# One inference step of a diffusion trunk on eight cores: a new order of loads before the first feed-forward unit, and one projection of the prompt's keys

### Which function is being tuned?

```python
D_MODEL, D_FF, N_MOD = 2048, 5632, 9
m = jax.nn.silu(cvec) @ w_ada + b_ada            # adaln: nine vectors shift, scale, gate, ...

def swiglu_sublayer(x, g, w_gate, w_up, w_down, shift, scale, gate):
    h = rms_norm(x, g) * (1 + scale) + shift
    f = (jax.nn.silu(h @ w_gate) * (h @ w_up)) @ w_down
    return x + 0.5 * gate * f

def mixer_inputs(x, g, w_in, shift, scale):
    h = rms_norm(x, g) * (1 + scale) + shift
    p = h @ w_in
    q, k, v, u, vg = jnp.split(p, ...)           # k is used in the attention and is an output (state_k)
    ...
# layer: FFN 1, mixer (attention | gMLP), FFN 2; then the final norm
# outputs: y_prompt, y_sample, state_k, state_v (the prompt's keys and values)
```

### What was edited?

The modulation slabs become half as wide (128 columns, 144 slabs in place of 72), with six in flight up to the first unit and three afterwards. TensorE takes modulation slab k first and x slab k after it, for k below 16, with the sums of squares spread between them. Unit 0 of F1S is started after sixteen of the half slabs, and the other sixteen that its input needs are taken at marks 7, 9 and 11 of it; coefficients and h are made in groups of 4, 4, 4, 2 and 2 feature chunks for all three tiles (`MOD1`). The gate's slabs are woven in from mark 24, the remaining 96 from mark 150, and downs begin after nine units (`lead` 9, with more activation buffers). The x staging buffers move to the space of the down weights, whose first loads wait for the last x slab. In the prompt's mixer inputs the keys are projected once, by tokens (`kc` for half of them, `kt` for the rest), evicted as f32 to the buffers from which they are stored, and transposed from there (`kx`); these buffers, 16 in place of 8, lie in the space of the prompt's x, which is stored to DRAM ahead (`xp_out`).

The diff, cut to its core:

```diff
-ADA = [x for k in range(8) for x in (8 + k, k)] + list(range(16, 72))
+ADA = [x for k in range(16) for x in (16 + k, k)] + list(range(32, 144))
+
+ADA_AT = [a % 6 if a < 32 else a % 3 for a in range(144)]
+ADA_PREV = [max([b for b in range(a) if ADA_AT[b] == ADA_AT[a]], default=None) for a in range(144)]
+
+MOD1 = [(0, 4), (4, 8), (8, 12), (12, 14), (14, 16)]
 
...
+        if kind == "kc":
+            ev.parts = []
+            for b in range(8):
+                part = Group()
+                part.i, part.kind, part.si, part.ts, part.ob, part.stprev = (ev.i, b), "kt", b // 4, b % 4, b, None
+                part.st = "act" if b % 2 == 0 else "dve"
+                ev.parts.append(part)
+                g.stores.append(part)
+                free[b] = [("mx_ev_" + part.st, (part.i, "st"))]
+            g.nst = 8
+            out.append(ev)
+            return ev
         if kind == "kb":
...
-        if kind in ("q", "v", "ck"):
+        if kind in ("q", "v", "ck", "kx"):
...
-            ev.ob = g.nst % 8
-            ev.stprev = g.stores[-8] if g.nst >= 8 else None
+            ev.ob = g.nst % 16
+            ev.stprev = g.stores[-16] if g.nst >= 16 else None
...
-    for t in g.tiles_all:
-        add("kb", tile=t)
-    if not g.isS:
-        for si in range(4):
-            for ts in range(g.nts):
+    if g.isS:
+        for t in g.tiles_all:
+            add("kb", tile=t)
+        out[-1].last_of_slab = True
+    else:
+
+        add("kc")
+        for c in range(4):
+            add("kx", cc=c)
+        for si in (2, 3):
+            for ts in range(4):
                 ev = add("kt", si=si, ts=ts)
             ev.last_of_slab = True
-    else:
-        out[-1].last_of_slab = True
+        for c in range(4, 8):
+            add("kx", cc=c)
...
+        self.stage = [f32(kb, 2048) for kb in (WD0, WD0 + 8, G1 + 12)]
+        self.sq4 = [b16(H0 + 32 + 4 * k, 2048).rearrange("p (r t) -> p r t", r=4) for k in range(2)]
...
-        self.ada_slabs = [b16(G1 + 8 * k, 4096).rearrange("p (c f) -> p c f", c=16) for k in range(3)]
+        self.ada_slabs = [b16(kb, 2048).rearrange("p (c f) -> p c f", c=16) for kb in (G1, G1 + 4, G1 + 8, G1 + 20, A0, A0 + 4)]
...
-        self.F1S = self.ffn("f1s", 1, self.sh, G0, A0, (self.w1g, self.w1u, self.w1d), 1, "silu", 3)
+        self.F1S = self.ffn("f1s", 1, self.sh, G0, A0, (self.w1g, self.w1u, self.w1d), 1, "silu", 9)
+        self.F1S.actb += [b16(G1 + 12 + 2 * k, 1024).rearrange("p (fc t) -> p fc t", fc=2) for k in range(6)]
...
-        g.ost = [f32(H0 + k, 256) for k in range(8)]
+        g.ost = [f32(H0 + k, 256) for k in range(16)]
...
                 e.wait_ge(S("x_tr"), (ts - 3, 3))
             e.h.dma_start(out=self.stage[ts % 3], in_=self.xs[ts * 128:(ts + 1) * 128, :]).then_inc(*S("x_in%d" % (ts % 3), True).up(ts))
+            if ts == 2:
+                e.h.dma_start(out=self.gains_t, in_=self.gains.rearrange("p (k c) -> p k c", k=4)).then_inc(*S("c_small", True).up("all"))
+                e.h.dma_start(out=self.gmix_t, in_=self.gains_mix).then_inc(*S("c_small", True).up("all"))
+                e.h.dma_start(out=self.bada_t, in_=self.b_ada).then_inc(*S("c_small", True).up("all"))
...
+        F = self.F1S
         for a in range(16):
             self.pool_ada(e, a)
-        F = self.F1S
         for hc in range(2):
             self.pool_gu(e, F, 0, hc, None)
             self.pool_gu(e, F, 1, hc, None)
-        for a in range(16, 19):
+        for a in range(16, 32):
             self.pool_ada(e, a)
-        self.pool_wd(e, F, 0, None)
-
         self.pool_gu(e, F, 0, 2, None)
         self.pool_gu(e, F, 1, 2, None)
+        for a in range(32, 35):
+            self.pool_ada(e, a)
+
+        e.wait_ge(S("x_tr"), (9, 3))
+        self.pool_wd(e, F, 0, None)
         self.pool_wd(e, F, 1, None)
-        weave(self.pool_ffn(e, F, self.GS), (self.pool_ada_side(e), 1, 5.5), (self.pool_ada_rest(e), 50, 16.5))
+        weave(self.pool_ffn(e, F, self.GS), (self.pool_ada_side(e), 24, 7), (self.pool_ada_rest(e), 150, 8.25), (self.pool_win(e), 946, 40))
...
+        else:
+            done.update({0: 0, 1: 0})
...
-        if a >= 3:
-            e.wait_ge(S("ada_mm"), a - 3)
-        e.h.dma_start(out=self.ada_slabs[a % 3], in_=self.w_ada[ADA[a]].rearrange("p (c f) -> p c f", c=16)).then_inc(
-            *S("ada_in%d" % (a % 3), True).up(a))
+        if ADA_PREV[a] is not None:
+            e.wait_ge(S("ada_mm"), ADA_PREV[a])
+        e.h.dma_start(out=self.ada_slabs[ADA_AT[a]], in_=self.w_ada[ADA[a]].rearrange("p (c f) -> p c f", c=16)).then_inc(
+            *S("ada_in%d" % ADA_AT[a], True).up(a))
 
     def pool_ada_side(self, e):
-        for a in range(16, 24):
+        for a in range(32, 48):
             self.pool_ada(e, a + 3)
             yield
 
...
+    def pool_win(self, e):
+
+        S = self.S
+        last = {u % 9: u for u in range(len(self.F1S.units))}
+        for si, used in ((0, ()), (1, (3, 4)), (2, (5, 6, 7, 8))):
+            e.wait_ge(S("ada_mm"), 143)
+            if used:
+                e.wait_ge(S("fd_mm"), ("f1s", max(last[k] for k in used), 15))
             self.pool_slab(e, self.GS, si)
+            yield
...
     def pe_program(self, e):
         S = self.S
         e.wait_ge(S("c_ident", True), "all")
+
         for k in range(16):
+            self.pe_ada(e, k)
             if k < 10:
                 self.pe_x_in(e, k)
-            if k in (3, 7, 9):
-                self.pe_norm1(e, (3, 7, 9).index(k))
-            self.pe_ada(e, k)
+            if 4 <= k < 8:
+                self.pe_norm1(e, 0, [k - 4])
+            elif 9 <= k < 12:
+                self.pe_norm1(e, 1, {9: [0, 1], 10: [2], 11: [3]}[k])
+            elif 12 <= k < 14:
+                self.pe_norm1(e, 2, {12: [0, 1], 13: [2, 3]}[k])
         e.wait_ge(S("x_ev_act"), (9, 2))
         e.wait_ge(S("x_ev_dve"), (9, 3))
-        weave(self.pe_ffn(e, self.F1S), (self.pe_ada_side(e), 1, 5.5), (self.pe_ada_rest(e), 50, 16.5), (self.pe_prompt_in(e), 60, 35))
+        weave(self.pe_ffn(e, self.F1S), (self.pe_ada_early(e), 7, 2),
+              (self.pe_ada_side(e), 24, 7), (self.pe_ada_rest(e), 150, 8.25), (self.pe_prompt_in(e), 160, 30))
...
+    def pe_ada_early(self, e):
+
+        for a, b in ((16, 24), (24, 28), (28, 32)):
+            for k in range(a, b):
+                self.pe_ada(e, k)
+            yield
+
...
     def pe_ada(self, e, a):
         S = self.S
-        e.wait_ge(S("ada_in%d" % (a % 3), True), a)
+        e.wait_ge(S("ada_in%d" % ADA_AT[a], True), a)
         if a == 0:
             e.wait_ge(S("sc_t"), "all")
-        if a in (16, 24):
-
-            e.wait_ge(S("mod_ev"), (0 if a == 16 else 32, 1))
-        for cc in range(2):
-            j = 2 * ADA[a] + cc
-            for dc in range(16):
-                mm = e.h.matmul(self.bank(4)[:, 2 * j:2 * j + 2], lhsT=self.ada_slabs[a % 3][:, dc, cc * 128:(cc + 1) * 128],
-                                rhs=self.scT[:, 2 * dc:2 * dc + 2], start=dc == 0, stop=dc == 15)
+        if a in (8, 16, 24, 28, 32, 48):
+
+            e.wait_ge(S("mod_ev"), (16 + {8: 0, 16: 4, 24: 8, 28: 12, 32: 14, 48: 16}[a], 1))
+        j = ADA[a]
+        for dc in range(16):
+            mm = e.h.matmul(self.bank(4)[:, 2 * j:2 * j + 2], lhsT=self.ada_slabs[ADA_AT[a]][:, dc, :],
+                            rhs=self.scT[:, 2 * dc:2 * dc + 2], start=dc == 0, stop=dc == 15)
         mm.then_inc(*S("ada_mm").up(a))
 
     def pe_ada_side(self, e):
-        for a in range(16, 24):
+        for a in range(32, 48):
             self.pe_ada(e, a)
             yield
 
...
+            if ev.kind == "kc":
+                for dc in range(16):
+                    e.wait_ge(S("n_h"), (g.n.name, g.tiles_all[0].name, dc))
+                    for b in range(8):
+                        if dc == 0 and b % 4 == 0:
+                            e.wait_ge(S("sl_in%d" % (b // 4), True), (nm, b // 4))
+                        mm = e.h.matmul(self.bank(b, 256), lhsT=g.hsub(dc, b % 4), rhs=g.slots[b // 4][:, dc, :], start=dc == 0, stop=dc == 15)
+                mm.then_inc(*S("mx_mm").up((nm, ev.i)))
+                continue
             for name, key in ev.prev or []:
...
+            if ev.kind == "kx":
+                for ts in range(4):
+                    part = g.kparts[ev.cc // 2, ts]
+                    e.wait_ge(S("mx_ev_" + part.st), (nm, part.i, "st"))
+                    mm = e.h.transpose(self.bank(ev.bank)[:, ts * 128:(ts + 1) * 128], g.ost[part.ob][:, ev.cc % 2 * 128:(ev.cc % 2 + 1) * 128], self.ident)
+                mm.then_inc(*S("mx_mm").up((nm, ev.i)))
                 continue
...
-        run(self.act_apply(e, self.n1, self.sh[:1]))
-        weave(self.act_ffn(e, self.F1S), (self.act_apply(e, self.n1, self.sh[1:]), 0, 0.75), (self.act_prompt_in(e), 60, 35))
+        s0, s1, s2 = self.sh
+        self.act_x_in(e, 0, 4)
+        self.act_norm1(e, 0, 3, [0, 1])
+        self.act_x_in(e, 4, 6)
```

(114 more changed lines are left out.)

40 lines of the change are left out of this document (14 added, 26 removed).

### What did one profiled run look like?

How to read it: one execution, slowest core, us unless ns; L and a number is a source line. 1 busy time by engine, 2 the same in 40 slices (tenths; PEclk the granted TensorE clock), 3 DMA queues, 4 the chain that set the end, 5 groups by cost and what they waited for, 6 DMA issues and landing times.

```text
span 4209.8 us, 65844 instructions; the slowest of 8 cores (4193.7 to 4209.8 us)
## 1 busy us (share of the span) xinstructions
PE 3998.2 (95%) x23312; PEld 2002.7 (48%) x23312; DVE 2363.4 (56%) x3636; ACT 870.0 (21%) x1375; POOL 272.1 (6%) x487
## 2 busy tenths in 40 slices
PE   4499999999999899899999899999999999999998
PEld 3255555555555458433333365444444444444445
DVE  1366666666666615256666723356666666666666
ACT  3300000000010524244444433340000000000004
POOL 0100000000000000000000000000000000000002
PEclk8699999999999999999999999999999999999999
DMA  9987777777553353867666889543322332332323
GB/s 203 170 139 120 121 114 123 129 121 122 96 91 51 100 112 63 198 108 129 130 123 125 152 181 191 111 86 56 51 51 51 51 56 46 53 58 41 60 41 131
DMA packets 98968, 436.97 MB, mean 104 GB/s; under 512 B 10080, under 2 KB 22624, under 8 KB 68448
## 3 DMA queue, kind: packets, MB, share of 16 engines
q0 software_dynamic: 66768, 343.44, 49.0%
q1 hardware_dynamic: 31888, 89.33, 6.5%
HBM read 740.49 MB, written 35.65 MB: 184 GB/s over the span
## 4 chain that ended last, share of the span: by engine, by line
PE 88%; DMA 6%; DVE 2%; ACT 2%; issue 1%; POOL 0%; SPq 0%; DVEq 0%; POOLq 0%; ACTq 0%
PE ps L1005 46%; PE ps L1016 23%; PE ps L1095 4%; PE ps L1201 4%; DMA arena<-w_ada 3%; PE ps L1092 3%; PE ps L1056 2%; PE ps L1131 2%; DMA arena<-xs 1%; DMA arena<-biasT 1%; PE ps L1118 1%; PE ps L910 1%; DMA arena<-xpscr 1%; DVE arena L1686 1%; PE ps L960 0%
## 5 line engine op out<-in xcount | busy, mean ns | idle before, releaser
L1005 PE MATMUL ps<-arena 128*128 128x512 bf16 (+1 forms) x9856 | 2421.6, 366 | 23.7 <-ACT arena L1428 7.8
L1686 DVE SCALAR_TENSOR_TENSOR arena<-ps,arena 128x512 f32<-128x512 f32 (+1 forms) x2464 | 1750.6, 712 | 1046.1 <-PE ps L1016 1019.7
L1005 PEld LDWEIGHTS ps<-arena 128*128 128x128 bf16 x9856 | 949.9, 98 | 1048.8 <-issue 92.8
L1016 PE MATMUL ps<-arena 128*128 128x512 bf16 (+1 forms) x4928 | 1391.3, 364 | 15.8 <-DVE arena L1672 8.2
L1016 PEld LDWEIGHTS ps<-arena 128*128 128x128 bf16 x4928 | 462.3, 98 | 543.8 <-issue 42.7
L1338 ACT ACTIVATE arena<-ps 128x512 f32<-128x512 f32 (+1 forms) x308 | 174.3, 566 | 2286.2 <-PE ps L1005 2282.3
L1095 PE MATMUL ps<-arena 128*128 128x256 bf16 x1920 | 211.9, 273 | 2.9 <-DVE arena L1744 2.0
L1468 ACT ACTIVATE arena<-ps 128x1024 bf16<-128x1024 f32 (+3 forms) x176 | 149.1, 847 | 257.2 <-PE ps L1118 257.1
L1095 PEld LDWEIGHTS ps<-arena 128*128 128x128 bf16 x1920 | 187.4, 98 | 26.0 <-issue 3.6
L1672 DVE TENSOR_TENSOR arena<-arena,ps 128x512 bf16<-128x512 f32 (+1 forms) x264 | 167.2, 633 | 37.0 <-PE ps L1005 23.2
L1201 PE MATMUL ps<-arena 128*128 128x512 bf16 x768 | 177.7, 379 | 4.3 <-DMA arena<-w_out 3.1
(11 more groups left out here) (100 smaller groups left out, 1374.4 us busy)
## 6 DMA issues: line engine op xcount, KB each, us to landing
arena<-w_ada POOLq DMA_DIRECT2D x72, 1024.0 KB, 12.3
arena<-w1g POOLq DMA_DIRECT2D x88, 512.0 KB, 8.2
arena<-w1u POOLq DMA_DIRECT2D x88, 512.0 KB, 11.6
arena<-w1d POOLq DMA_DIRECT2D x44, 1024.0 KB, 10.5
arena<-w_in POOLq DMA_DIRECT2D x40, 1024.0 KB, 11.8
arena<-w2g POOLq DMA_DIRECT2D x44, 512.0 KB, 5.1
arena<-w2u POOLq DMA_DIRECT2D x44, 512.0 KB, 5.5
arena<-w2d POOLq DMA_DIRECT2D x22, 1024.0 KB, 7.9
```

The lines of the kernel that those rows point to most:

```text
L1005: mm = e.h.matmul(self.bank(bank, n), lhsT=slab[:, dc, :], rhs=T.h(dc), start=dc == 0, stop=dc == 15)
L1016: mm = e.h.matmul(self.bank(2 + k % 2, n), lhsT=F.wd[fg % 2][:, fc, i * 128:(i + 1) * 128], rhs=F.actb[u % len(F.actb)][:, fc, 0:n], start ...
L1686: e.h.scalar_tensor_tensor(T.x(i), self.bank(2 + nd % 2, n), self.coef[:, T.s, F.gk, i:i + 1], T.x(i), ALU.mult, ALU.add).then_inc(*S("fd_ ...
```

### What were the times without the change?

| | |
|---|---|
| median of 3 runs | 4212.66 us (lowest 4209.53) |
| the profiled execution's own time | 4211.88 us |
| span of its slowest core (core 3) | 4209.8 us (cores 4193.7 to 4209.8) |
| granted TensorE clock by core | 0.980 to 0.983 |
| TensorE busy | 3998.2 us, 95% of the span |
| VectorE, ScalarE, GpSimd busy | 56%, 21%, 6% |
| chain that ended last | TensorE 88%, DMA 6% |
| DMA | 436.97 MB moved, HBM read 740.49 MB |

### What did the forecast say?

The prediction took loads to bound the kernel up to 240 us, TensorE afterwards. 4212 us less 42 (start) less 8 (keys) gave about 4163 us, expected between 4138 and 4190; within 2%: 0.94.

### Faster or slower?

Run time went down by 1.1%.

The changed kernel took 4165.02 and 4166.95 us against 4209.53 and 4212.66 us before; the ratio is 0.9893, 95% interval [0.9864, 0.9922]: 1.1% faster, within 2%. (The medians of all runs, 4395.99 and 4449.08 us, hold executions in which the cores of one die had a lower clock, and say nothing on the change; the profiled execution of one experiment has this on cores 0 to 3, and there cores 4 to 7 are compared.) Over the eight cores the mean span of the profiled execution went from 4201.2 to 4158.2 us, 43.0 us less.

What follows compares the result with a forecast made beforehand.

Steps and rivals of the forecast that it cites:

- the gain of the start: First feed-forward units: start as if at 148 us instead of 197, 49 us gained, 7 given back, 42 left.
- the sum: Whole kernel: 4212 less 42 for the start less 8 for the keys, about 4163 us.
- What bounds the start: Kernel start: bound by loads up to 240 us, afterwards by TensorE; 170 GB/s where modulation slabs dominate.
- When unit 0 can end: First unit: ends on the 32nd half slab, 158 us after 12 us for 2 MB of weights, plus 4 us.
- the way to the other side: Nine units starve on weights, then downs caught up two units at a time run at VectorE's pace: 4225 us; slower by over 2%: 0.02.
- The state before, as if units had begun at 197 us: Kernel before, at about 240 us: unit work done was worth 43 us at full clock, as if begun at 197.
- 7 us given back under the nine units: The eight units after unit 0: some 88 us, needing about 16 MB, 94 us at 170 GB/s; 7 us lost.
- Starting unit 0 on half of the modulation: First unit: starts on half the modulation, has 14 us done at its end; counted within the 49 us gained.
- The keys: Prompt's keys: 28 us of matmuls go, 4 us of transposes come, TensorE idles 10 to 18 us; 8 us gained.

### Why the prediction came out close in its sum, and wrong in two of its terms

The main cause of the gain of 45 us (1.1%; 43 us in the mean of the cores) is that the sixteen half slabs of the gate vector were taken out of the first three feed-forward units. Before, TensorE waited 26.0 us for them within those units (core 5) and had a granted clock of 0.70 from 150 to 200 us; with the gate slabs put back into the first three units, the downs begun after three units, and everything else of the change kept, the kernel took 4195.8 us in place of 4165.0, and the latents' mixer inputs began at 1429.5 us, as before the change (1430.4), in place of 1399.5 us. The second cause is that the prompt's keys are projected once: with them projected twice again the kernel took 4175.8 us.

The step that failed is the gain of the start: 42 us were promised and 31 came in the mean of the cores, chiefly because the catch-up of the put-off down projections stood in the sum with nothing and cost 7 us.

- **What bounds the start.** The prediction said loads until about 240 us, TensorE afterwards. Right for the kernel before: its DMA share is 1.01 to 1.03 from 100 to 250 us. After the change it is 1.03 from 100 to 200 us, and TensorE is busy without a break from 200 to 250 us. By the Trainium skill, page "Trainium Kernel Development and Optimization", Key Constraints, transfers issued from the Sync, Scalar and GpSimd queues all run on the same 16 DMA engines and interleave; the trace agrees, as in another full stretch, from 2396 to 2540 us, GpSimd's queue takes 80.3% and the Sync queue 21.4% of them (core 5).
- **When unit 0 can end.** Predicted: the 32nd half slab, the last that the first input needs, at 158 us, and the end of unit 0 at 162 us. Measured on core 5: 151.9 and 157 us (about 158 us in the mean). The 12 us set aside for 2 MB of gate and up weights were too many: on core 3, which the prediction had read, the last slab needed was used at 144.8 us before and at 152.3 us after, 7.5 us later.
- **The gain of the start, 42 us predicted, 31 measured (34 from the slowest core to the slowest).** The catch-up of the downs is the largest part of the miss. At the first down projection the changed kernel has six units more behind it, 384 matmuls or 69 us at full clock, and begins it at 262.4 us in place of 231.4: it is 38 us ahead. From there to the latents' mixer inputs it needs 1137.0 us, and the kernel before 1199.0 us: 62 us less, for 69 us fewer of matmuls. So 7 us are lost while the downs are caught up two units at a time. The prediction had named this only as the way to the other side, at its worst. Of the 7 us, 5 are seen as idle time from 300 to 500 us (core 5: 6.4 us against 1.4, nearly all of it in 20 waits of at most 0.5 us for VectorE's additions); the other 2 are not located. With six units ahead of the downs in place of nine the idle time there was 2.9 us. The rest of the miss is a matter of which core was read.
- **The state before, as if units had begun at 197 us.** This came from scaling busy time with the clock. Counted in matmuls, core 3 had done three units, 35 us at full clock, and 6.5 us of gate slabs by 236.9 us, as if begun at 196 us, so the reading was right for that core; but it is the latest of the eight, and in the mean it is 190 us (231.4 less the same 41 us). These 7 us are missing in the mean and not from slowest core to slowest. The earlier end of unit 0 gave 4 us back.
- **7 us given back under the nine units.** Right in size, for another reason. From the end of unit 0 to the first down projection some 104 us passed in the mean, for 96 us of matmuls: 8 us lost. The prediction had set 94 us of loads against 88 us of matmuls (6 us, which its sum took as 7) and left out the half slabs' own matmuls, 16 times 0.41 us. Of loads there was one wait of 2.7 us on core 5, after which 28 matmuls took 8.21 us at a granted clock of 0.50 and then 0.81; one of 3.4 us was for ScalarE. That the size came out is luck in part. The nine units are needed for the bytes: with the same gate slabs within six units TensorE waited 14.3 us for them and the kernel took 4175.7 us. Loading the first down weights later brought nothing (4166.9 us); a wait of 3 us only moved from 186 to 240 us.
- **Starting unit 0 on half of the modulation.** Not priced by itself. It is worth 3 to 6 us: with all of shift and scale taken first, unit 0 ended 11 us later, the latents' mixer inputs began 3.4 us later and the kernel took 4170.6 us.
- **The keys, 8 us predicted, 10 to 11 measured.** The prediction said that 24 us of matmuls would go and TensorE would idle 10 to 18 us for the store of the prompt's x. Right in kind and in size: 10.7 us of idle in the mean of the cores. What it didn't see is that the wait costs almost nothing by itself. With buffers of their own for the first keys it was gone, and the kernel was 2 us faster: 8.7 us of waits stood at the projection of the queries, in place of 1.0, for buffers whose 128 KB stores had not landed, while the DMA engines were full from 2416 to 2536 us. It was not tested whether more buffers or fewer transfers would bring the rest.
- **The sum.** 50 us and 4163 us were predicted; 4165.0 and 4167.0 us were measured, 45 us less than before. From the slowest core to the slowest the start gave 34 us in place of 42 and the keys 11 in place of 8; in the mean of the cores it is 31 and 10, and 2 us more in stretches that the change doesn't touch, which no run here explains. That the sum came within 5 us is luck in part, as the errors had opposite signs.

What stays open: which part of 31 us the order of x and slabs and the six in flight would bring alone. With the gate back in place all of them together brought 1 us, but a kernel with the new places of the gate and the old order was not run, nor one with the gate back in place and wider slabs.

### What carries over to other kernels?

When the start is bound by loads, list what the first units need and when: what is needed late (here the gate vector, wanted only at the first down projection) must not be woven in early, and work that needs none of it can be put ahead for as long as its bytes take. Speeding up what comes ahead of such a wait brought 1 us here until the wait itself was moved; and what is put off has to be caught up (7 us here), so price the catch-up at the pace of the engine that does it. Read the state of more than one core before pricing: here the one that was read was 5 us behind the mean. Before removing an idle stretch of 10 us, look at the DMA share of its stage: here it was 1.0, and 8 of the 10 us came back elsewhere.

### What did the runs show of the hardware?

- **A wait costs more than its length.** With the down weights loaded later, 28 matmuls of 512 columns took 6.20 us (221 ns each) before an idle wait of 3.05 us, and 9.11 us after it, at a granted clock of 0.50 for the first 4.4 us and 0.81 for the next 5. After a longer start with TensorE nearly idle (8.48 us busy of 50, granted clock 0.50, which is 1.2 of the 2.4 GHz) the 64 matmuls of unit 0 took 16.30 us, 255 ns each, with the clock at 0.50 up to 155 us, at 0.85 in the mean of the next 5 us and at 1.00 behind them. The Trainium skill, page "TensorE: Matmul & The Clock Gate", Part 1, has the array run at half of its 2.4 GHz when it has been little busy. These rows agree.
- **Small stores landed late beside large loads.** With the DMA engines full, stores of 128 KB from the Sync queue landed after 69.0 us in the median on core 3 and 54.9 us on core 5, slabs of 1 MB from GpSimd's queue after 14.2 and 12.9 us. With buffers of their own for the first keys it was 67.4 and 23.4 us on core 3. A buffer that is reused after such a store is free much later than its size suggests.
- **With f32 read and bf16 written, the bytes written come at 166 to 175 GB/s per core** in the full stretches from 100 to 200 us: 172 and 170 before the change on core 5, with slabs of 1 MB and three in flight, 166 and 175 after it, with slabs of 512 KB and six in flight.
